# First norm: modulation weights load first, VectorE modulates the first block, squares in quarters, sums inside a projection

**Trace summary.** The page is one execution under the profiler, slowest core; times in us unless marked ns, Lnnn a source line. Parts: engine busy times, 40 slices in busy tenths (PEclk is TensorE's granted clock), DMA queues, the critical chain, the costliest instruction groups (busy, mean ns, idle before and its releaser), DMA issues.

```text
span 1181.1 us, 14201 instructions; the slowest of 8 cores (1172.8 to 1181.1 us)
## 1 busy us (share of the span) xinstructions
PE 1021.5 (86%) x4880; PEld 455.5 (39%) x4880; DVE 535.6 (45%) x669; ACT 483.0 (41%) x687; POOL 191.5 (16%) x154
## 2 busy tenths in 40 slices
PE   1378789888797788749989899999999999999995
PEld 0123334443343333314434344444444444444442
DVE  4567446464764727473556575312421242124213
ACT  3456353757566635683152334410331033013201
POOL 2000030334325232452233400100000000000000
PEclk9998889998898989869999899999999999999998
DMA  9944201253342322286232559792102010101101
GB/s 215 245 80 143 36 5 18 36 73 55 53 72 40 51 36 39 40 141 150 102 112 90 124 144 183 131 200 57 72 1 72 1 72 22 50 1 72 72 1 71
DMA packets 20918, 93.80 MB, mean 79 GB/s; under 512 B 2417, under 2 KB 5105, under 8 KB 13810
## 3 DMA queue, kind: packets, MB, share of 16 engines
q0 software_dynamic: 12960, 45.09, 23.7%
q1 hardware_dynamic: 7890, 47.81, 11.4%
HBM read 121.20 MB, written 16.78 MB: 117 GB/s over the span
## 4 chain that ended last, share of the span: by engine, by line
PE 73%; DVE 9%; DMA 7%; issue 6%; ACT 4%; POOL 0%; DVEq 0%; ACTq 0%; SPq 0%; POOLq 0%
PE bank L567 19%; PE bank L552 19%; PE bank L527 4%; PE bank L498 4%; PE bank L377 4%; PE bank L514 4%; DMA wf<-win 4%; PE bank L459 3%; PE bank L467 2%; PE bank L362 2%; PE bank L444 2%; DVE mult L1053 2%; DVE mult L1050 2%; PE bank L389 2%; DMA wy<-win 2%
## 5 line engine op out<-in xcount | busy, mean ns | idle before, releaser
L552 PE MATMUL bank<-hT,w_s 128*128 128x512 bf16 x1024 | 222.3, 379 | 0.0
L567 PE MATMUL bank<-hid,w_s 128*128 128x512 bf16 x1024 | 221.7, 379 | 0.0
L552 PEld LDWEIGHTS bank<-hT,w_s 128*128 128x128 bf16 x1024 | 100.2, 98 | 122.2 <-issue 2.3
L567 PEld LDWEIGHTS bank<-hid,w_s 128*128 128x128 bf16 x1024 | 100.2, 98 | 120.8
L824 ACT ACTIVATE hid<-bank 128x512 bf16<-128x512 f32 x128 | 76.3, 596 | 133.3 <-PE bank L552 133.2
L1121 DVE TENSOR_TENSOR hid<-hid 128x512 bf16<-128x512 bf16 x128 | 53.6, 424 | 141.4 <-ACT hid L824 141.4
L444 PE MATMUL bank<-xc,wgt 128*128 128x512 bf16 (+1 forms) x160 | 57.8, 439 | 27.1 <-ACT thr L744 26.4
L1314 POOL TENSOR_TENSOR thr<-aa 128x2304 f32<-128x2304 f32 x16 | 67.2, 4201 | 67.7 <-ACT aa L750 67.7
L475 PE MATMUL bank<-hT,wy 128*128 128x512 bf16 x256 | 59.8, 390 | 13.1 <-DMA wy<-win 10.8
L744 ACT ACTIVATE thr<-bank,hv 128x512 f32<-128x512 f32 (+1 forms) x80 | 51.6, 645 | 38.5 <-PE bank L444 38.2
L498 PE MATMUL bank<-hT,wg_s 128*128 128x512 bf16 x256 | 60.8, 399 | 6.6 <-ACT g L790 6.6
(11 more groups left out here) (143 smaller groups left out, 1223.0 us busy)
## 6 DMA issues: line engine op xcount, KB each, us to landing
w_s<-w POOLq DMA_DIRECT2D x16, 1024.0 KB, 22.0
xb<-x SPq DMA_DIRECT2D x4, 2048.0 KB, 15.9
wmb_s<-wmb POOLq DMA_DIRECT2D x16, 512.0 KB, 5.5
xp<-x SPq DMA_DIRECT2D x8, 1024.0 KB, 7.3
x_scr<-xp SPq DMA_DIRECT2D x8, 1024.0 KB, 6.8
wma<-wma POOLq DMA_DIRECT2D x4, 1024.0 KB, 20.8
x2a<-x_scr SPq DMA_DIRECT2D x4, 1024.0 KB, 5.2
x2b<-x_scr SPq DMA_DIRECT2D x4, 1024.0 KB, 7.3
```

The lines of the kernel that those rows point to most:

```text
L552: ins = e.matmul(banks[W1B[i % 4]][:], lhsT=w1[:, ff, k, :], rhs=hT[:, b, k, :], start=k == 0, stop=k == 7)
L567: ins = e.matmul(banks[W2B[i % 3]][:], lhsT=w2[:, j, f, :], rhs=hid[:, f, :], start=f == 0, stop=f == 31)
```

**Old kernel.**

| | us |
|---|---|
| median of 3 runs | 1182.79 |
| profiled execution, its time | 1182.59 |
| profiled execution, span of the slowest core | 1181.1 |
| TensorE matmul busy | 1021.5 (86%) |
| VectorE busy | 535.6 (45%) |
| ScalarE busy | 483.0 (41%) |
| GpSimd busy | 191.5 (16%) |

**Reference program.**

```python
x = x + grid_pos_embed(n_lat, x.dtype)[None]
mod_l = split(silu(c) @ w_mod + b_mod, 6)      # sh1, sc1, ...
h_lat = rms_norm(x, g_mix) * (1 + sc1) + sh1
h_ctx = rms_norm(ctx, g_mix) * (1 + sc1c) + sh1c
ux, uy, uf, ug = split_in_cols(h_lat @ w_in)   # RG-LRU, gate, Fourier, merge gates
ux_c = h_ctx @ w_in[:, :1024]
...                                            # conv, gates, scans, 2-D DFT, merge, MLP, last norm
```

**Patch.** GpSimd no longer waits for the first block before it loads wma and wf. The loads of blocks 2 to 4 wait until the second wf tile has landed, where they waited for the third wma tile. GpSimd's loads of the RG-LRU gate weights and later ones wait for block 3. VectorE modulates block 0 with eight tensor_scalar operations; ScalarE keeps the others. The squares of a block are taken in four quarters with two alternating buffers; TensorE sums four partial tiles for blocks 0 and 1, and two for the later ones. The sums of blocks 2 and 3 stand behind the first group of the Fourier projection of the block before, and that of the context behind `in_x(0, 2)`. ScalarE copies out the first RG-LRU head (`x_out`) in place of VectorE. The tables' loads wait for the modulation of blocks 2 and 3 as before, with the counts lowered by the eight operations that moved.

```diff
--- before.py
+++ after.py
...
@@ -277,7 +280,7 @@
         e.dma_start(out=pos[:], in_=pos_d).then_inc(d_pos, 16)
         e.dma_start(out=xb[0][:], in_=x_d[2]).then_inc(d_x[0], 16)
         e.dma_start(out=xb[1][:], in_=x_d[3]).then_inc(d_x[1], 16)
-        e.wait_ge(d_wma[2], 16)
+        e.wait_ge(d_wf[1], 16)
         e.dma_start(out=xb[2][:], in_=x_d[0]).then_inc(d_x[2], 16)
         e.dma_start(out=xb[3][:], in_=x_d[1]).then_inc(d_x[3], 16)
         e.dma_start(out=xcb[:], in_=ctx_d).then_inc(d_x[4], 16)
...
@@ -285,9 +288,9 @@
         e.dma_start(out=fcm[:], in_=fc_d).then_inc(d_four, 16)
         e.dma_start(out=alt[:], in_=alt_d).then_inc(d_four, 16)
         e.dma_start(out=odd[:], in_=odd_d).then_inc(d_four, 16)
+        e.wait_ge(a_h, 16)
+        e.dma_start(out=ctab[:], in_=ct_d.rearrange("a p k n -> p a k n")).then_inc(d_tab[0], 16)
         e.wait_ge(a_h, 24)
-        e.dma_start(out=ctab[:], in_=ct_d.rearrange("a p k n -> p a k n")).then_inc(d_tab[0], 16)
-        e.wait_ge(a_h, 32)
         e.dma_start(out=stab[:], in_=st_d.rearrange("a p k n -> p a k n")).then_inc(d_tab[1], 16)
 
         def save(b):
...
@@ -339,11 +342,15 @@
     def pe_prog(e):
         def norm_sum(n):
             w = CT if n == 4 else 512
+            parts = range(4) if n < 2 else (0, 2)
             if n >= 2:
                 e.wait_ge(a_rt, n - 1)
-            for i in range(2):
-                e.wait_ge(v_red, 2 * n + i + 1)
-                ins = e.matmul(banks[6 + n % 2][:, 0:w], lhsT=ones[:], rhs=red[i][:, 0:w], start=i == 0, stop=i == 1)
+            for q in parts:
+                if n < 2:
+                    e.wait_ge(v_tree, 4 * n + q + 1)
+                else:
+                    e.wait_ge(v_red, 2 * (n - 2) + q // 2 + 1)
+                ins = e.matmul(banks[6 + n % 2][:, 0:w], lhsT=ones[:], rhs=red[q][:, 0:w], start=q == 0, stop=q == parts[-1])
                 ins.then_inc(pe_sum, 1)
 
         def in_four(n):
...
@@ -357,10 +364,14 @@
                 else:
                     e.wait_ge(v_fold, 2 * (g + 1))
                 for k in range(8):
-                    if g == 0:
-                        e.wait_ge(a_h, 8 * n + k + 1)
+                    if g == 0 and n == 0:
+                        e.wait_ge(v_hm, k + 1)
+                    elif g == 0:
+                        e.wait_ge(a_h, 8 * (n - 1) + k + 1)
                     ins = e.matmul(banks[i % 4][:], lhsT=wf[g][:, k, :], rhs=hT[:, BO[n], k, :], start=k == 0, stop=k == 7)
                 ins.then_inc(pe_u, 1)
+                if g == 0 and 1 <= n <= 2:
+                    norm_sum(n + 1)
 
         def in_x(h, b):
 
...
@@ -588,13 +599,11 @@
             ins.then_inc(pe_mod, 1)
         in_four(0)
         in_x(0, 0)
-        norm_sum(2)
         in_four(1)
         in_x(0, 1)
-        norm_sum(3)
-        norm_sum(4)
         in_four(2)
         in_x(0, 2)
+        norm_sum(4)
         in_four(3)
         in_x(0, 3)
         in_x(0, 4)
...
@@ -676,21 +685,20 @@
 
 
     def act_prog(e):
-        def squares(n):
+        def squares(n, q):
             src = xcb if n == 4 else xb[n]
             w = CT if n == 4 else 512
-            for i in range(2):
-                if n == 4:
-                    e.wait_ge(d_x[4], 16)
-                else:
-                    e.wait_ge(v_add, 2 * n + i + 1)
-                if 2 * n + i > 0:
-                    e.wait_ge(v_red, 2 * n + i)
-                e.activation(out=sq[:, :, 0:w], in_=src[:, 4 * i:4 * i + 4, :], func=AF.Square).then_inc(a_sq, 1)
+            if n == 4:
+                e.wait_ge(d_x[4], 16)
+            else:
...
@@ -711,13 +718,19 @@
                     e.activation(out=hT[:, BO[n], k, :], in_=xb[n][:, k, :], func=AF.Identity,
                                  scale=hv[:, GMOD1 + k:GMOD1 + k + 1], bias=modL[:, k:k + 1]).then_inc(a_h, 1)
 
-        def mirror(n):
-            for g in range(4):
-                i = 4 * n + g
-                e.wait_ge(pe_u, i + 1)
-                if n == 0:
-                    e.activation(out=mir[g][:, 1024:1025], in_=banks[i % 4][:, 0:1], func=AF.Identity)
-                e.activation(out=mir[g][:, n * 512:(n + 1) * 512], in_=banks[i % 4][:], func=AF.Identity).then_inc(a_mir, 1)
+        def mirror(n, g):
+            i = 4 * n + g
+            e.wait_ge(pe_u, i + 1)
+            if n == 0:
+                e.activation(out=mir[g][:, 1024:1025], in_=banks[i % 4][:, 0:1], func=AF.Identity)
+            e.activation(out=mir[g][:, n * 512:(n + 1) * 512], in_=banks[i % 4][:], func=AF.Identity).then_inc(a_mir, 1)
+
+        def x_out(b):
+            e.wait_ge(pe_f, b + 1)
+            if b == 0:
+                e.wait_ge(p_zero, 4)
+            dst = uxcp[:, 2:2 + CT] if b == 4 else uxp[:, 2 + BO[b] * 512:2 + (BO[b] + 1) * 512]
+            e.activation(out=dst, in_=banks[4 + b % 2][:, 0:CT if b == 4 else 512], func=AF.Identity).then_inc(v_f, 1)
 
         def z_out(g):
             for j in range(0, 4, 2):
...
         e.wait_ge(v_pre, 1)
-        squares(0)
+        for q in range(4):
+            squares(0, q)
         root(0)
-        squares(1)
+        for q in range(4):
+            squares(1, q)
         root(1)
-        modulate(0)
-        modulate(1)
-        squares(2)
-        mirror(0)
+        modulate(1, range(0, 6))
+        squares(2, 0)
+        squares(2, 1)
+        modulate(1, (6, 7))
+        squares(2, 2)
+        squares(2, 3)
+        for g in range(4):
+            mirror(0, g)
+        x_out(0)
+        mirror(1, 0)
         root(2)
-        mirror(1)
-        squares(3)
-        modulate(2)
-        squares(4)
+        squares(3, 0)
+        squares(3, 1)
+        mirror(1, 1)
+        squares(3, 2)
+        squares(3, 3)
+        mirror(1, 2)
+        mirror(1, 3)
+        modulate(2, range(8))
+        x_out(1)
         root(3)
+        for q in range(4):
+            squares(4, q)
+        x_out(2)
+        modulate(3, range(8))
         root(4)
-        modulate(3)
-        modulate(4)
+        modulate(4, range(8))
+        x_out(3)
+        x_out(4)
         e.wait_ge(d_id, 16)
         diag(0)
         for g in range(4):
...
@@ -954,15 +985,29 @@
                 v = xb[n][:, 4 * i:4 * i + 4, :].rearrange("p k (r c) -> p k r c", r=8)
                 e.tensor_tensor(out=v, in0=v, in1=rows if i == 0 else cols, op=ALU.add).then_inc(v_add, 1)
 
+        def tree(n, q):
+            w = CT if n == 4 else 512
+            e.wait_ge(a_sq, 4 * n + q + 1)
+            if n > 0 and q == 0:
+                e.wait_ge(pe_sum, SUMS[n])
+            e.tensor_tensor(out=red[q][:, 0:w], in0=sq[q % 2][:, 0, 0:w], in1=sq[q % 2][:, 1, 0:w],
+                            op=ALU.add).then_inc(v_tree, 1)
+
         def reduce(n):
             w = CT if n == 4 else 512
-            for i in range(2):
-                e.wait_ge(a_sq, 2 * n + i + 1)
-                e.tensor_tensor(out=sq[:, 0:2, 0:w], in0=sq[:, 0:2, 0:w], in1=sq[:, 2:4, 0:w], op=ALU.add).then_inc(v_tree, 1)
-                e.wait_ge(v_tree, 2 * n + i + 1)
-                if n > 0:
-                    e.wait_ge(pe_sum, 2 * (n - 1) + i + 1)
-                e.tensor_tensor(out=red[i][:, 0:w], in0=sq[:, 0, 0:w], in1=sq[:, 1, 0:w], op=ALU.add).then_inc(v_red, 1)
+            for q in range(4):
+                tree(n, q)
+                if n >= 2 and q % 2 == 1:
+                    e.wait_ge(v_tree, 4 * n + q + 1)
+                    e.tensor_tensor(out=red[q - 1][:, 0:w], in0=red[q - 1][:, 0:w], in1=red[q][:, 0:w],
+                                    op=ALU.add).then_inc(v_red, 1)
+
+        def modulate(n):
+            e.wait_ge(v_hv, 2)
+            e.wait_ge(v_xn, 2 * n + 2)
+            for k in range(8):
+                e.tensor_scalar(out=hT[:, BO[n], k, :], in0=xb[n][:, k, :], scalar1=hv[:, GMOD1 + k:GMOD1 + k + 1],
+                                scalar2=modL[:, k:k + 1], op0=ALU.mult, op1=ALU.add).then_inc(v_hm, 1)
 
         def normalise(n):
             w = CT if n == 4 else 512
...
@@ -1172,21 +1214,21 @@
                                op0=ALU.add, op1=ALU.mult).then_inc(v_hv, 1)
         e.scalar_tensor_tensor(out=hv[:, GMOD1C:GMOD1C + 8], in0=modC[:, 8:16], scalar=1.0,
                                in1=vecs[:, V_GMIX:V_GMIX + 8], op0=ALU.add, op1=ALU.mult).then_inc(v_hv, 1)
+        modulate(0)
         add_pos(2)
         reduce(2)
-        x_out(0, 0)
         add_pos(3)
         normalise(2)
-        x_out(0, 1)
         reduce(3)
+        fold(2, 0)
+        fold(2, 1)
+        normalise(3)
         reduce(4)
-        normalise(3)
-        fold(2)
+        fold(2, 2)
+        fold(2, 3)
         normalise(4)
-        x_out(0, 2)
-        fold(3)
-        x_out(0, 3)
-        x_out(0, 4)
+        for g in range(4):
+            fold(3, g)
         z_out(0)
         for b in range(5):
             conv_out(0, b)
...
@@ -1319,7 +1361,6 @@
             e.tensor_tensor(out=yv(h), in0=mult[1][:, 0:T].rearrange("p (b t) -> p b t", b=4), in1=yv(h),
```

(55 more changed lines are left out.)

**After the run.** Run time went up by 0.64%.

| | before | after |
|---|---|---|
| median of 20 executions, us | 1181.99 | 1194.28 |
| profiled execution, its time, us | 1182.59 | 1195.22 |
| profiled execution, span of the slowest core, us | 1181.1 (core 6) | 1193.7 (core 2) |
| TensorE / VectorE / ScalarE busy, us | 1021.5 / 535.6 / 483.0 | 1037.9 / 535.1 / 480.1 |

The changed kernel is slower by a ratio of 1.0064, 95% interval 1.0032 to 1.0095.

What follows compares the result with a forecast made beforehand. Loads bound the kernel until 70 us, then a norm and projection chain for 48 us; third projection 15 us earlier, about 6 us taken back, projections ending near 109 instead of 117.40: 8 us off, 1175 us, range 1166 to 1187.

Steps and rivals of the forecast that it cites:

- TensorE begins some 9 us earlier: First Fourier projection: second wf tile lands near 46 us, VectorE modulates block 0 from then, TensorE begins 9 us earlier.
- The third projection some 15 us earlier: Third projection, no longer behind sums of block 3 and context, starts about 78 us, called 15 us earlier than 98.34.
- I take about 6 us back: Fourth projection waits for folds, normalising and context squares, ScalarE copies precede convolutions: 6 us of the third projection's gain lost.
- The other side: Strongest way to slower: GpSimd's queue gets little share, second wf tile lands at 60 us, block 2 at 70; about 1192 us.

Runs made afterwards that it cites:

- the extra matmuls: Changed kernel plus 20 matmuls whose results nothing reads, 8 among the modulation matmuls and 12 behind them; 5 even executions, median 1180.3 us, 3 pairs at 1194.57 to 1199.29 us.

**Why the prediction was wrong.**

The forecast was 1175 us, 8 us less than before, with a range of 1166 to 1187 us; the kernel took 1194.28 us. Two steps failed. The forecast had no term for a fall of TensorE's clock, which made 13 us of the median. And where the clock did not fall, its sum of waits gave at most about 1 us of the 8.

**The main cause.** In 10 of 17 executions two cores of one die ended some 14 us behind the others, at a mean clock near 0.92 instead of 0.94. In the one of them that was profiled, these two were granted 0.81 instead of 1.00 from 65 us on, until 227. By 214 us its core 2 stood 13.5 us behind core 0, and it ended at 1193.7 us, where the six undisturbed cores ended at 1173.8 to 1179.9. That is the slowdown: the 7 executions without such a fall had a median of 1180.84 us, against 1181.96 us for the 18 of the kernel before, none of which took over 1182.79 us. The prediction had no term for such a fall of the clock.

The change made falls frequent in this comparison (10 of 17 against none of 18), but not everywhere. In two later ones on one chip the changed kernel fell in 3 executions of 21, the kernel before in none of 38, and the ratios were 1.0022 and 1.0011, both with intervals across 1. The kernel before is not free of lowered clocks either: two executions beside those 38, at 1202.96 and 1204.74 us, show a whole die lowered by unequal amounts. Against these, 3 of 21 does not tell the two kernels apart.

**What sets the clock off stays open.** It does not need the new load order (with the old order under the new programs 4 of 10 executions fell), nor VectorE's work beside the block loads (with VectorE held back until the first projection had ended 4 of 5 fell, the profiled one near 104 us), nor, it seems, a clock that rises inside the first projection (with TensorE kept busy ahead of it 3 of 8 fell). The new load order under the old programs was not run on a chip where the changed kernel is known to fall, so the new order of the engines' work is the likeliest part and is not shown. The two falls seen in traces came with TensorE at full clock without a pause and VectorE at work, but the kernel before has such stretches too.

The Trainium skill, in "TensorE: Matmul & The Clock Gate", Part 1 (The HAM clock gate), describes a peak-current limit that takes a whole die to 13/16 of the clock, 0.81. The level agrees with the 0.81 here; the extent does not, since cores 0 and 1 of the same die kept 1.00 while cores 2 and 3 were at 0.81, and the measurement decides. In another execution of the changed kernel, of 1195.84 us, all four cores of the die had a mean near 0.92, so the extent varies.

**"TensorE begins some 9 us earlier": failed.** The weights came nearly as forecast: block 2, which waits for the second Fourier tile, was issued at 47.87 us (forecast 46, from transfers of 13, 25 and 3 us, which add up to 41 and not to the 43 that was written). But the first projection began at 56.13 us on core 0, later than the 54.58 of before; it only ended sooner, the next one starting at 65.03 instead of 67.93, as it no longer waited for weights. The forecast added up the transfers and did not ask when the first two blocks would land among them. Beside the weights block 0 landed at 20.5 us instead of 12.2 on core 0 (VectorE's first wait for it), and block 1 only at 33.1. The chain of positions, squares, sums, root and normalising then ran until 54.3 us, and VectorE modulated at 55.4, not 46. The Trainium skill says in "DMA: Bandwidth & Descriptors", Issuing engines are not separate DMA queues, that transfers of several engines run on the same DMA engines and interleave; the two landings agree. The new load order under the old programs shows the same price by itself: its first projection began at 59.65 us, and the kernel took 5.9 us more.

**"The third projection some 15 us earlier": right in its size.** It began at 82.31 us against 96.77 on an undisturbed core, 14.5 us. Block 3 landed at 65.94 us on core 2 (forecast 64). The start that the forecast named, about 78 us, was 4 us too early, and 78 against 98.34 would have been 20 us and not 15; that the difference came out is in part luck.

**"I take about 6 us back": too small by half.** This was the forecast's allowance for the fourth projection's waits and ScalarE's copies. On core 0 12.5 of the 14.5 us were lost again before the transforms. The third projection with its sums took 13.75 us instead of 8.38, paced by ScalarE one operation at a time. The clock was granted at 0.50 meanwhile (86 to 90 us), which is the 1.2 GHz level, so that the sums behind it took 3.42 us where those of the block before took 1.88. TensorE then waited for the context's sums: 6.34 us from the start of the third block's RG-LRU projection to the fourth Fourier projection, instead of 1.72. The fourth, paced again, took 9.46 us instead of 6.91. That is 5.4 + 4.6 + 2.5 = 12.5 us. The rest, 1.9 us, was gone by the second transform, where ScalarE makes the diagonals after its copies: the second half of the first transform came 0.7 us earlier than before (116.89 to 117.61), the second transform 0.4 us later (123.31 to 122.94).

**So nothing was left to carry to the end.** Undisturbed executions of the changed kernel took 1180.84, 1180.74 and 1180.85 us where the kernel before took 1181.96, 1181.05 and 1180.69: between 1.1 us less and 0.2 us more, where 8 us less was forecast. The new load order is only worth having with the new programs, and the reverse: the new programs with the old load order cost 2.5 us on one chip and 3.0 on another, the new order with the old programs 5.9 us, and with ScalarE modulating block 0 the changed kernel took 1.1 us more than the kernel before.

**The other side** was forecast at about 1192 us, by late weights. The time came near that, for another reason: the second Fourier tile was nearly in time, so the nearness is luck.

**What to carry to other kernels.**

When a load is moved ahead of another on shared queues, work out the landing of both, and follow the chain behind the one that is moved back. A wait that is shortened at the start of a stage is worth only what is left at its end: read the stage with all its in-order engines, and price an engine that paces matmuls one by one at half clock. Look at the clock of every core and at the single executions before explaining a median; where they fall into two groups, each needs its own cause.

**What was not expected of the hardware.**

A granted clock of 0.81 on two cores of a die, with the other two at 1.00. In the trace of the changed kernel it is neither of TensorE's two levels (1.2 and 2.4 GHz, granted 0.50 and 1.00) nor a mix of them, since every slice of 2 us from 66 to 80 us reads the same; TensorE had run at full clock since about 60 us. It began at the same time on both cores, lasted from 65 to 227 us of the span, and had cost 13.5 us by 214. With VectorE held back the profiled fall was as long: 0.81 from 104 to 264 us on cores 2 and 3, and 1.00 again from 266, though the work in it was another stretch of the kernel. In some executions all four cores of the die had the low mean (1195.84 us of the changed kernel, 1203.64 with VectorE held back, 1196.43 with the old load order). The changed kernel and three variants (VectorE held back, the extra matmuls, the old load order) fell on one chip, while all 30 counted executions of four variants on another chip were even, the old load order's among them.
